# Sliding-window attention: each row's maximum is subtracted before the exponential, with queries on partitions and the probabilities transposed by TensorE

### Which function is being tuned?

```python
def sliding_window_attention_sinks(q, k, v, sinks):
    ...
    scores = jnp.einsum("bnqkgd,bnjkd->bnkgqj", qb, kw).astype(jnp.float32) * (1.0 / math.sqrt(d))
    ...
    scores = jnp.where(mask[None, :, None, None], scores, NEG_BIG)
    sink = sinks.astype(jnp.float32).reshape(1, 1, kvh, grp, 1, 1)
    m = jnp.maximum(jnp.max(scores, axis=-1, keepdims=True), sink)
    p = jnp.exp(scores - m)
    p = p / (jnp.sum(p, axis=-1, keepdims=True) + jnp.exp(sink - m))
    o = jnp.einsum("bnkgqj,bnjkd->bnqkgd", p.astype(v.dtype), vw)
    return o.reshape(bsz, s, h * d)
```

### What does the change do?

The scores now have queries on partitions. For one pair of block and key head the four heads fill two PSUM banks, each with two heads of 256 keys (before and own side by side). The mask comes first, as the matmul that opens each bank; VectorE takes the maximum of each row of each head, one `tensor_reduce` per bank, and forms the negated larger one of maximum and sink; ScalarE takes the exponential of each head with that as its bias. The result has queries on partitions, so TensorE transposes it in eight 128x128 pieces into a further bank, and ScalarE or VectorE copies it out as the stationary operand of the product with the values, which stays as it was. The sink's exponential is now taken per row. The six bf16 tiles that were three pools of two (for the conversion of weights, the norms and the probabilities) become one pool of six, of which a pair takes two. `DMAT` is False, `MASKPE` and `QMAJ` True, `EARLY` 0, so the paths with DMA transposes and extra conversions are not taken.

```diff
+    def rmax(self, out, in_):
+        return self.put("dve", [("rmax", (out, in_), {})], [in_], [out], (width(in_) + 130) / 960.0)
...
+def _rmax(P, out, in_):
+    return P.add("dve", lambda e: e.tensor_reduce(out, in_, mybir.AxisListType.X, ALU.max), [in_], [out])
...
+DMAT = False
+QMAJ = True
+MASKPE = True
+EARLY = 0
...
-        bgpool = pool("bgo", 2, [128, D], BF16)
+        b2pool = pool("b2k", 6, [128, D], BF16)
         tmpool = pool("tm", 10, [128, 512], F32)
-        xnpool = pool("xnb", 2, [128, D], BF16)
-        ptpool = pool("ptb", 2, [128, 1024], BF16)
...
+            R.ts("dve", par(l, "nsnk", 0, 8), par(l, "snk", 0, 8), -1.0, ALU.mult)
...
+                    if QMAJ:
+                        pb, ptb = R.buf(b2pool), R.buf(b2pool)
+                        sa, sb_ = R.buf(pm), R.buf(pm)
+                        lo = 0 if prev else 128
+                        sv = [(sa, sb_)[i // 2][:, (i % 2) * 256 + lo:(i % 2) * 256 + 256] for i in range(4)]
+                        group = []
+                        for h2, s in ((0, sa), (2, sb_)):
+                            if MASKPE:
+                                group.append((s.rearrange("p (h k) -> p h k", h=2)[:, :, lo:256], IDB[:],
+                                              spread(MSKF[:, lo:256], [[0, 2], [1, 256 - lo]]), True, False))
+                            for i in (h2, h2 + 1):
+                                group.append((sv[i], QT[prt, i, blk * 128:(blk + 1) * 128],
+                                              KT[prt, blk * 128 + lo:blk * 128 + 256], not MASKPE,
+                                              not MASKPE or i == h2 + 1))
+                        R.mms(group, (sb_, pb, ptb, yb))
+                        mx, nm = small(4), small(4)
+                        for i, s in ((0, sa), (2, sb_)):
+                            s2 = s.rearrange("p (h k) -> p h k", h=2)[:, :, lo:256]
...
+                            R.rmax(mx[:, i:i + 2], s2)
+                        R.stt("dve", nm, mx, -0.125, par(l, "nsnk", g * 4, 4), ALU.mult, ALU.min)
+                        for i in range(4):
+                            R.act(pb[:, i * 256 + lo:(i + 1) * 256], sv[i], AF.Exp, scale=0.125, bias=nm[:, i:i + 1])
+                        es4 = small(4)
+                        R.tt("dve", es4, par(l, "snk", g * 4, 4), nm, ALU.add)
+                        R.act(es4, es4, AF.Exp)
+                        hs = [i * 2 + h for i in range(4) for h in range(0 if prev else 1, 2)]
...
+                            p = R.buf(pm).bitcast(BF16)
+                            R.trs([(p[:, k * 128:(k + 1) * 128], pb[:, k * 128:(k + 1) * 128]) for k in hs], IDB[:])
+                            if prev:
+                                R.flex(lambda: R.copy("act", ptb, p), lambda: R.copy("dve", ptb, p))
+                            else:
+                                for k in hs:
+                                    R.copy("dve", ptb[:, k * 128:(k + 1) * 128], p[:, k * 128:(k + 1) * 128])
+                        cur = [ptb[:, (2 * i + 1) * 128:(2 * i + 2) * 128] for i in range(4)]
+                        prv = [ptb[:, 2 * i * 128:(2 * i + 1) * 128] for i in range(4)]
...
-                            group.append((o, ptb[:, 512 + hh * 128:512 + (hh + 1) * 128], VA[:, blk, g, :], True, False))
-                        group.append((o, ptb[:, hh * 128:(hh + 1) * 128], VA[:, blk + 1, g, :], not prev, True))
+                            group.append((o, prv[hh], VA[:, blk, g, :], True, False))
+                        group.append((o, cur[hh], VA[:, blk + 1, g, :], not prev, True))
...
-                    R.tt("dve", den, pov[:, :, 64], par(l, "esnk", g * 4, 4), ALU.add)
+                    R.tt("dve", den, pov[:, :, 64], es4, ALU.add)
```

More of the change, by code:

```diff
@@ L451 @@
 DMA_ISSUE = 0.12
+DMAT_COST = 1.6
 class Plan:
@@ L768, in mms, with dmat @@
         return op
+    def rmax(self, out, in_):
+        return self.put("dve", [("rmax", (out, in_), {})], [in_], [out], (width(in_) + 130) / 960.0)
+    def dmat(self, out, in_, also=()):
+        n = 256 * width(in_)
+        return self.put("sp", [("dmat", (out, in_), {})], [in_], [out], DMA_ISSUE, nbytes=int(n * DMAT_COST), also=also)
     def trs(self, group, ident):
@@ L784, in dma, with _dmat @@
         return self.put("sp", [("dma", ("sp", out, in_), kw)], [in_], [out], DMA_ISSUE, nbytes=n, also=also)
+def _dmat(P, out, in_):
+    return P.add("sp", lambda e: e.dma_start_transpose(out, in_), [in_], [out], dma=True)
+def _rmax(P, out, in_):
+    return P.add("dve", lambda e: e.tensor_reduce(out, in_, mybir.AxisListType.X, ALU.max), [in_], [out])
 def _scan(P, out, a, u, h0):
@@ L801 @@
 PROG_CALLS = {"act": Prog.act, "tt": Prog.tt, "ts": Prog.ts, "stt": _stt, "copy": Prog.copy, "recip": Prog.recip,
-              "memset": Prog.memset, "mm": Prog.mm, "tr": Prog.tr, "dma": Prog.dma, "scan": _scan, "select": _select}
+              "memset": Prog.memset, "mm": Prog.mm, "tr": Prog.tr, "dma": Prog.dma, "scan": _scan, "dmat": _dmat, "rmax": _rmax, "select": _select}
 WNAMES = ["ffn1_pre_g", "ffn1_w_gu", "ffn1_w_down", "ffn1_post_g", "mix_pre_g", "w_in",
@@ L821 @@
                ("lam", 2), ("ccw", 62), ("ccb", 2), ("lng", 2), ("lnb", 2), ("c1", 2), ("c2", 2), ("hba", 2),
-               ("hbx", 2), ("snk", 8), ("esnk", 8)]:
+               ("hbx", 2), ("snk", 8), ("esnk", 8), ("nsnk", 8)]:
     PC[_n] = (_o, _w)
@@ L899, in build @@
         IDF = GATE[:, 0, 0:128]
+        MSKF = MSK[:].rearrange("p a b -> p (a b)")
         smc = [0]
@@ L918, in build @@
         R.memset("pool", MSK[:], 0.0)
-        R.select(MSK[:, 0, :], MSK[:, 0, :], [[1, 128]], ALU.is_ge, -30000.0, 0, -1)
-        R.select(MSK[:, 1, :], MSK[:, 1, :], [[-1, 128]], ALU.is_gt, -30000.0, 0, 1)
+        if QMAJ:
+            R.select(MSK[:, 0, :], MSK[:, 0, :], [[1, 128]], ALU.is_gt, -1e30, 0, -1)
+            R.select(MSK[:, 1, :], MSK[:, 1, :], [[-1, 128]], ALU.is_ge, -1e30, 0, 1)
+        else:
+            R.select(MSK[:, 0, :], MSK[:, 0, :], [[1, 128]], ALU.is_ge, -30000.0, 0, -1)
+            R.select(MSK[:, 1, :], MSK[:, 1, :], [[-1, 128]], ALU.is_gt, -30000.0, 0, 1)
         R.memset("dve", ONES[:], 1.0 / 256.0)
@@ L1000, in convert @@
                 f = R.buf(stpool)
-                o4 = R.buf(bgpool)[:, 0:2 * n_in] if back else h[:, k0 * n_in:(k0 + 2) * n_in]
+                o4 = R.buf(b2pool)[:, 0:2 * n_in] if back else h[:, k0 * n_in:(k0 + 2) * n_in]
                 also = () if back else (h,)
@@ L1076, in prenorm @@
         def prenorm(xt, xnt, t):
-            xb = R.buf(xnpool)
+            xb = R.buf(b2pool)
             ss = small()
@@ L1083, in prenorm @@
                    lambda: R.ts("pool", xb, xt, rs, ALU.mult))
+            o = xnt[:, :, t * 128:(t + 1) * 128]
+            if DMAT:
+                R.dmat(o, xb)
+                return
             p = R.buf(pt).bitcast(BF16)
             R.trs([(p[:, k * 128:(k + 1) * 128], xb[:, k * 128:(k + 1) * 128]) for k in range(8)], IDB[:])
-            o = xnt[:, :, t * 128:(t + 1) * 128]
             i = p.rearrange("p (k c) -> p k c", k=8)
@@ L1264, in mixer @@
                     prt = slice(g * 64, (g + 1) * 64)
[L1265 to L1277, removed]
+                    if QMAJ:
+                        pb, ptb = R.buf(b2pool), R.buf(b2pool)
[15 more added lines that the diff above has]
+                            s2 = s.rearrange("p (h k) -> p h k", h=2)[:, :, lo:256]
+                            if not MASKPE:
+                                R.tt("dve", s2, s2, spread(MSKF[:, lo:256], [[0, 2], [1, 256 - lo]]), ALU.add)
+                            R.rmax(mx[:, i:i + 2], s2)
[6 more added lines that the diff above has]
+                        hs = [i * 2 + h for i in range(4) for h in range(0 if prev else 1, 2)]
+                        if DMAT and prev:
+                            R.dmat(ptb.rearrange("p (k c) -> p k c", k=8), pb)
+                        else:
+                            p = R.buf(pm).bitcast(BF16)
+                            R.trs([(p[:, k * 128:(k + 1) * 128], pb[:, k * 128:(k + 1) * 128]) for k in hs], IDB[:])
+                            if prev:
+                                R.flex(lambda: R.copy("act", ptb, p), lambda: R.copy("dve", ptb, p))
+                            else:
+                                for k in hs:
+                                    R.copy("dve", ptb[:, k * 128:(k + 1) * 128], p[:, k * 128:(k + 1) * 128])
+                        cur = [ptb[:, (2 * i + 1) * 128:(2 * i + 2) * 128] for i in range(4)]
+                        prv = [ptb[:, 2 * i * 128:(2 * i + 1) * 128] for i in range(4)]
+                    else:
+                        sc = R.buf(pm)
+                        qv = QT[prt, :, blk * 128:(blk + 1) * 128]
+                        group = [(sc.rearrange("p (h q) -> p h q", h=4), KT[prt, 128 + blk * 128:256 + blk * 128], qv,
```

(18 more changed lines are left out.)

### Where does the old version spend its time?

One profiled execution on the slowest core, in us unless ns is written; L12 is line 12 of the kernel. 1 busy time (PEld: TensorE's weight loads), 2 busy tenths in 40 slices (PEclk: granted clock), 3 DMA queues, 4 the chain that ended last, 5 costly groups with the idle time before them and its releaser, 6 DMA issues.

```text
span 5184.1 us, 95344 instructions; the slowest of 8 cores (5133.8 to 5184.1 us)
## 1 busy us (share of the span) xinstructions
PE 4763.7 (92%) x23268; PEld 2196.9 (42%) x23724; DVE 3360.6 (65%) x5389; ACT 2909.0 (56%) x6004; POOL 875.5 (17%) x620
## 2 busy tenths in 40 slices
PE   5659889999998999999999999999999999998799
PEld 2224334444444444444444444444444444443344
DVE  4466866667667676765767676575766657665755
ACT  3255665565756647565564656556465655644654
POOL 0010110211202121111212111121111212213301
PEclk9879999999999999999999999999999999999799
DMA  8865899885958868544534445453444545344234
GB/s 250 283 188 183 254 290 286 258 263 166 278 202 258 254 191 264 186 177 155 187 132 160 163 152 177 155 187 131 161 161 151 179 155 188 136 147 166 78 114 143
DMA packets 287778, 985.98 MB, mean 190 GB/s; under 512 B 26392, under 2 KB 119808, under 8 KB 215552
## 3 DMA queue, kind: packets, MB, share of 16 engines
q1 hardware_dynamic: 287232, 979.86, 57.3%
HBM read 865.46 MB, written 114.29 MB: 189 GB/s over the span
## 4 chain that ended last, share of the span: by engine, by line
PE 79%; DMA 7%; issue 5%; DVE 3%; ACT 3%; POOL 2%; SPq 1%; DVEq 0%; ACTq 0%; POOLq 0%
PE psb L316 77%; DMA stg<-ffn_w_gu 3%; DMA stg<-ffn_w_down 2%; PE psb L320 2%; SPq L323 1%; POOL xnb L294 1%; ACT mt L282 1%; DVE mt L285 1%; POOL mt L285 1%; DMA scr_gu<-bgo 1%; DMA scr_win<-bgo 0%; DVE xres L798 0%; DMA mring<-scr_win 0%; DVE yc L798 0%; ACT tm L282 0%
## 5 line engine op out<-in xcount | busy, mean ns | idle before, releaser
L316 PE MATMUL psb<-xnT,ring 128*128 128x512 bf16 x10991 | 2507.0, 385 | 117.7 <-ACT ring L282 22.0
L316 PEld LDWEIGHTS psb<-xnT,ring 128*128 128x128 bf16 x11264 | 1111.0, 99 | 1474.5 <-issue 212.1
L282 ACT ACTIVATE tm<-psb 128x512 f32<-128x512 f32 x1120 | 665.0, 594 | 1340.6 <-PE psb L316 1321.5
L316 PE MATMUL psb<-ring,hT 128*128 128x512 bf16 x5511 | 1244.9, 382 | 52.5 <-DVE ring L307 33.3
L282 ACT ACTIVATE tm<-tm 128x512 f32<-128x512 f32 x1472 | 912.9, 627 | 106.9 <-ACT tm L282 3.4
L316 PEld LDWEIGHTS psb<-ring,hT 128*128 128x128 bf16 x5632 | 550.0, 98 | 711.3 <-issue 75.4
L798 DVE SCALAR_TENSOR_TENSOR yc<-cin,par,yc 128x512 f32<-128x512 bf16 x960 | 735.7, 827 | 1.6
L307 DVE COPY tm<-psb 128x512 f32<-128x512 f32 x704 | 482.3, 687 | 328.5 <-ACT tm L282 314.8
L285 DVE TENSOR_TENSOR tm<-tm,psb 128x512 f32<-128x512 f32 x704 | 478.9, 684 | 200.6 <-PE psb L316 190.1
L294 POOL TENSOR_SCALAR tm<-tm,small 128x512 f32<-128x512 f32 x97 | 173.7, 1791 | 1826.7 <-DVE tm L285 1189.2
L285 DVE TENSOR_TENSOR hT<-tm 128x512 bf16<-128x512 f32 x565 | 407.7, 727 | 52.7 <-ACT tm L282 7.3
(11 more groups left out here) (115 smaller groups left out, 3041.2 us busy)
## 6 DMA issues: line engine op xcount, KB each, us to landing
ring<-scr_gu SPq DMA_DIRECT2D x330, 1024.0 KB
ring<-scr_dn SPq DMA_DIRECT2D x120, 1024.0 KB
stg<-ffn_w_gu SPq DMA_DIRECT2D x352, 256.0 KB
mring<-scr_win SPq DMA_DIRECT2D x48, 1024.0 KB
ring<-scr_dn SPq DMA_DIRECT2D x60, 768.0 KB
stg<-ffn_w_down SPq DMA_DIRECT2D x88, 512.0 KB
mring<-scr_wout SPq DMA_DIRECT2D x32, 1024.0 KB
scr_gu<-ring SPq DMA_DIRECT2D x22, 1024.0 KB
```

Of the source, the lines that this page charges most:

```text
L282: return self.add("act", lambda e: e.activation(out, in_, func, **kw), reads, writes)
L316: return self.add("pe", lambda e: e.matmul(out, lhsT, rhs, start=start, stop=stop), [lhsT, rhs], [out])
```

### How fast was the old version?

| | |
|---|---|
| time, median of 3 runs | 5210.83 us (5198.69 to 6019.92) |
| the profiled execution, its time | 5185.65 us |
| its span on the slowest core | 5184.1 us |
| TensorE matmul busy | 4763.7 us (92%) |
| VectorE busy | 3360.6 us (65%) |
| ScalarE busy | 2909.0 us (56%) |
| chain that ended last, by engine | PE 79%, DMA 7%, issue 5%, DVE 3%, ACT 3%, POOL 2% |

### What was expected?

TensorE was taken to set the pace. 5211 us plus 74 for transposes plus 35 for longer waits gave 5320 us, 2.1% slower, 8 in 10 between 5245 and 5410.

### What happened to the run time?

Change in run time: +1.3%.

The kernel after takes 1.0126 times the time of before, 95% interval 1.0095 to 1.0156: with 5208 us before, about 5273 us, 65 us more. The profiled execution took 5273.02 us.

A forecast was written before the change was run, and what follows sets the result against it.

The forecast's parts named there:

- What TensorE is given comes out in the end, 74 us for the transposes.: Attention on TensorE, the pacing engine: 1016 new transposes at 73 ns each add 74 us in full.
- 96.4 us of every 100 busy: Middle of the program: TensorE sets the pace, FFN matmuls of neighbouring chunks filling the attention's gaps; it idles 3.6%.
- Half of the 66 us wait for the probabilities again, 35 us.: Scores to probabilities: path about 4 us longer through two more engines; TensorE's 66.1 us wait grows by half, 35 us.
- The shared buffers take back the waits.: Six shared buffers start norms and conversions earlier; with transposes at 52 ns falling into idle time, it ends near 5215 us.
- The loads.: VectorE goes from 65% to about 69% of the span, ScalarE's smaller exponentials add some 80 us; neither becomes the limit.

### Why was the prediction right in direction and wrong in its terms?

The forecast was 2.1% slower, 5320 us; measured were 1.3%, about 5273 us, within the range. The outcome that it gave the larger chance, over 2% slower (0.50), did not come; within 2% (0.46) did. That the sum came near is luck: it priced the transposes at three times their net cost, left out a gain of 39 us, and did not consider the order of the engines, which alone moves this kernel by 1.5%.

**Main cause of the outcome.** Against a kernel with the attention of before that only shares the pool of six tiles, the new attention is 2.0% slower as planned (1.0126 over 0.9925) and 2.4% slower with both planned in a second order (0.9980 over 0.9743). The shared pool, planned anew, gives 0.75% back (0.9925). The difference of the two is the 1.3%. How much is seen against the kernel before depends on the order that the planner fixes: the kernel after, with the same work in an order planned with a delay of 0.24 us for 0.22, took 0.9980 of before, no slowdown at all. In the measured order TensorE stands for 6.3 to 7.2 us at the start of the mixer in each of six visits in the middle of the program, behind VectorE's scan, four maxima and the copy that frees an FFN bank, and then runs at the lower clock for a while (0.74 over 20 us). In the other order these waits are gone: TensorE is idle for 10 us in six visits, against 62 to 76, and a visit takes 296.0 us for 307.4.

**"What TensorE is given comes out in the end, 74 us for the transposes."** The busy time was about right: the transposes kept TensorE busy for 79.7 us more, though there are 1008 and not the 1016 that the prediction counted. The net price was not. 1024 transposes put into the kernel before, without moving anything else, kept TensorE busy for 82 us and cost 23: TensorE's idle time fell by 26 us, and its busy time grew by 51 only, with the granted clock at 0.969 for 0.963; some of the 82 is overlap with the matmuls around. Taking seven of eight out of the kernel after gave 0.4%, about 21 us. The step that failed is reading "96.4 us of every 100 busy" as no room: over the whole program TensorE was idle for 420 of 5184 us, and work put beside waits went with a higher clock.

**"Half of the 66 us wait for the probabilities again, 35 us."** The amount is close to the 32 us by which TensorE's idle time grew, the place is wrong, so that is luck as well. The idle time before the products with the values fell from 71.7 to 13.8 us; in the order of the kernel after, FFN matmuls stand between the scores and these products, 110 in a row in the visit looked at. The waits moved to the FFN matmuls behind VectorE's copies, 51.1 us. The time of the maxima itself is a small part of these waits: over 32 keys instead of 256 a maximum took 216 ns for 681, the wait in a visit fell by 1.2 us, and the visits were no shorter.

**"The shared buffers take back the waits."** The prediction had it as the strongest way to no slowdown and put nothing into the sum. The kernel with the attention of before and the shared pool took 39 us less than before, and 2.6% less in the second order. So there is a gain, and it belonged in the sum; how much of it is the buffers and how much the new order is not shown.

**The loads.** VectorE went to 68% (69 forecast). ScalarE got 154 us, not 80. The exponentials of 256 columns took 477 ns, 195.0 us for 496, against 144.5 us for the 252 of 512 before, so they added some 50 us; what the sum left out are 66 of the 124 copies, 66.6 us, and the sink's exponentials per row, 25.4 us. Neither engine limits the middle of the program, where they are busy for 69% and 60%.

**What was not in the forecast: the order.** One change of the planner's input moved two kernels by 1.5 and 1.8%, more than the whole measured effect. A different instruction list gets a different order, and its luck is part of the measured number.

**What stays open.** Which part of the attention makes up the 2.0 to 2.4%. The versions without the maximum (1.0052), without transposes (1.009, one execution) and with neither (1.0044) each have an order of their own, and the spread of two orders exceeds their differences. The profiles show only where the time stands: on the slowest core of each that has all its matmul records, the kernel after spans 5265.9 us with TensorE busy for 4851.9, the one with the shared pool alone 5148.4 with 4778.8, so 73 us more busy, of which the transposes alone could be all (191.6 us for all 128x128 ones against 109.9), and 44 more idle. The kernel before was not run in another order, so whether it would gain as much was not tried, and two orders don't make a distribution.

### What carries over to other kernels?

Where host code fixes the order of the engines, a change of 1 to 2% can be the order and not the work: run the same work in another order, or put the new work into the old order, before you give a cause. A busy share of 96% does not say that added work comes out in full: here 82 us of added busy time cost 23 us. A profile that lacks records shows idle time that isn't there; count the matmuls against the weight loads before you compare idle times. A per-visit difference that equals a price to the nanosecond is still to be tested by taking the priced thing away.

### What did the runs show of the hardware?

The granted clock fell with TensorE's long waits: over the 20 us around a wait of 6.73 us it was 0.74, around one of 5.48 us, in the kernel with maxima over 32 keys, 0.74 as well, around one of 4.13 us 0.83, and in six visits with 10 us of idle time in all 1.00. In steps of 2 us the first of these reads 1.00 up to 3234 us, 0.50 from 3236 to 3244, and 1.00 again from 3246: the lower level came during the wait and stayed into the work after it. The Trainium skill, page "TensorE: Matmul & The Clock Gate", part 1, has it that an idle TensorE is gated to half its clock and that activity releases it; this trace agrees (0.50 and 1.00).

Transposes seem to count as activity here: with 1024 more of them the granted clock of the eight cores rose, from between 0.963 and 0.967 to between 0.968 and 0.971. It is not settled, since taking 868 out of the kernel after left it as it was (0.957 to 0.962, then 0.958 to 0.960). The Trainium skill, page "TensorE: Matmul & The Clock Gate", part 4 (PE-mode transpose), says that the full clock does not engage for transposes and gives about 275 ns for one in a kernel; here a single record lasts 226 to 231 ns, each took 73 to 80 ns of TensorE's busy time, in rows of eight (111.9 us for 1536 before, 82.4 us for the 1024 added), and in the kernel after's second order 32 in a row took 1.95 us in a stretch whose granted clock was 1.00. The measurement decides.
